# Hybrid mixer with a grouped MoE: how the last two expert blocks reach the output rows

### Which function is being tuned?

```python
x = x + (mixed @ w_out[l])
h = rms_norm(x, norm_ffn[l])
x = x + hier_moe(h, ...)      # 64 experts, each token goes to its top 2
return rms_norm(x, norm_final)
```

### What does the change do?

Block 0 of the last pair isn't scattered any more: its rows stay in `yb[0]`, and a second matrix `picks[0]` adds them on PE, as those of block 1. A second scatter of zeros at the start stands for both blocks' rows in `y_rows`. SP waits only for the scatters of the pair before, and reads tiles 0 and 1 as soon as the last `up` of block 0 has freed their buffers; `gfin` and tiles 2 and 3 follow when its `down` has freed theirs. The identity matmuls go. The choices of tiles 0 and 1 are added by DVE ahead of the last block's rows, those of tiles 2 and 3 by POOL. For tiles 2 and 3 the second half of the scaling is a product with `gfin` on POOL and one with the reciprocal root on ACT. Some semaphores get a second use under a new name (`both_ok`, `rec_ok`, `gained_ok`, `fin2_ok`).

```diff
-        ptok, picks = big[:, 61, :], big[:, 60, :]
+        ptok = big[:, 61, :]
+        picks = [ptok, big[:, 60, :]]
@@ wait_y_out
-                eng.wait_ge(y_out[1], 16 * (r + 1))
+                eng.wait_ge(y_out[1], 16 * (r + 2))
@@ sync
-            for k in range(2):
-                sp.wait_ge(y_out[k], nlast * 16 + 16)
-                sp.sem_inc(passed, 1)
+            sp.wait_ge(y_out[0], nlast * 16)
+            sp.sem_inc(passed, 1)
+            sp.wait_ge(y_out[1], nlast * 16 + 32)
+            sp.sem_inc(passed, 1)
             for i in range(NTT):
+                if i == 2:
+                    sp.wait_ge(down_ok, nlast * 2 + 1)
+                    sp.sem_inc(passed, 1)
+                    sp.dma_start(gfin, I["norm_final"].rearrange("(a d) -> a d", a=1).to_broadcast([P, D])).then_inc(gain_in, 16)
                 for k in range(2):
                     sp.dma_start(fbuf(i, k), yd[T * k + P * i:T * k + P * i + P, :]).then_inc(x_io[i], 16)
-                if i == 2:
-                    sp.dma_start(gfin, I["norm_final"].rearrange("(a d) -> a d", a=1).to_broadcast([P, D])).then_inc(gain_in, 16)
             for i in range(NTT):
                 for h in range(2):
-                    sp.wait_ge(fin_ok, 2 * i + h + 1)
+                    if h and i >= DVT:
+                        sp.wait_ge(fin2_ok, FIN2_OK + i - DVT + 1)
+                    else:
+                        sp.wait_ge(fin_ok, 2 * i + h + 1 - max(i - DVT, 0))
...
@@ gpsimd
-            nc.gpsimd.indirect_dma_start(ydg, bass.IndirectOffsetOnAxis(ap=idxs[:, NBLK - 1:NBLK], axis=0), yb[1], None,
+            for k in range(2):
+                nc.gpsimd.indirect_dma_start(ydg, bass.IndirectOffsetOnAxis(ap=idxs[:, LAST + k:LAST + k + 1], axis=0), yb[1], None,
...
-            scatter(nlast, 0, LAST, None)
+            for i in range(DVT, NTT):
+                pool.wait_ge(x_io[i], 32 + X_PARTS[i])
+                for h in range(2):
+                    hs = slice(D // 2 * h, D // 2 * h + D // 2)
+                    nc.gpsimd.tensor_tensor(fbuf(i, 1)[:, hs], fbuf(i, 1)[:, hs], fbuf(i, 0)[:, hs], ALU.add).then_inc(both_ok, 1)
+            pool.wait_ge(gain_in, 32)
+            for i in range(DVT, NTT):
+                pool.wait_ge(fsum_ok, 4 * i + 4)
+                nc.gpsimd.tensor_tensor(fbuf(i, 0)[:, D // 2:], fbuf(i, 1)[:, D // 2:], gfin[:, D // 2:], ALU.mult).then_inc(gained_ok, 1)
@@ scalar, behind the root of tile i
+                if i >= DVT:
+                    act.wait_ge(gained_ok, GAINED_OK + i - DVT + 1)
+                    act.wait_ge(rec_ok, REC_OK + i - DVT + 1)
+                    x = fbuf(i, 0)[:, D // 2:]
+                    nc.scalar.activation(x, x, ACT.Copy, scale=st[:, 40 + i:41 + i]).then_inc(fin2_ok, 1)
@@ vector
-            sc(picks, ptok, wrap[:, NBLK - 1:NBLK], None, ALU.is_equal)
+            sc(picks[1], ptok, wrap[:, NBLK - 1:NBLK], None, ALU.is_equal)
+            v.settle()
+            sc(picks[0], ptok, wrap[:, NBLK - 2:NBLK - 1], None, ALU.is_equal)
@@ block_, ahead of the wait for the last down
                 if nr is None:
-                    both_choices(0)
+                    for i in range(DVT):
+                        both_choices(i)
@@ last_sum
-                dve.wait_ge(x_io[i], 32 + X_PARTS[i])
                 for j, c in enumerate(LAST_ORDER):
+                    if i >= DVT:
+                        dve.wait_ge(both_ok, BOTH_OK + 2 * (i - DVT) + c // 2 + 1)
@@ last_scale
-                for h in range(2):
+                for h in range(2 if i < DVT else 1):
@@ tensor
+            def picked(i, k, q):
+
+                for g in range(GR):
+                    c = NQ * g + q
+                    last = nc.tensor.matmul(ps[4 * (i % 2) + c][:], picks[k][B * g:B * g + B, P * i:P * i + P], yb[k][B * g:B * g + B, 512 * q:512 * q + 512],
+                                            start=(k == 0), stop=(k == 1), skip_group_check=True)
+                    if k == 1:
+                        last.then_inc(fps_ok, 1)
@@ pair
+                else:
+                    pe.wait_ge(y_ok[0], NQ * r + NQ)
+                    pe.wait_ge(u_ok, 2 * r + 2)
+                    picked(0, 0, 0)
                 gather_hidden(r, 1, first)
+                if not more:
+                    picked(0, 0, 1)
                 down(r, 1, first)
@@ behind the last pair (first_choices and last_block are removed)
+            for i in range(NTT):
                 for q in range(NQ):
+                    if i == 0:
+                        pe.wait_ge(y_ok[1], NQ * nlast + q + 1)
+                    else:
+                        if i > 1:
+                            pe.wait_ge(fsum_ok, 4 * (i - 2) + 2 * q + 2)
+                        picked(i, 0, q)
+                    picked(i, 1, q)
```

More of the change, by code:

```diff
@@ L458, in build @@
         lora_high = big[0:LW + LA, 81, :]
+        both_ok, BOTH_OK = vmu_ok, 1
+        rec_ok, REC_OK = gelu_ok, 1
+        gained_ok, GAINED_OK = lot_ok, 2
+        fin2_ok, FIN2_OK = cen_ok, WT
         U_GLU, U_RMS5, U_LRU, U_RMSL = 0, 4, 5, 13
@@ L847, in scatter @@
                 pool.sem_inc(passed, 1)
-                if after is not None:
-                    scalars(k, after)
+                scalars(k, after)
                 nc.gpsimd.tensor_copy(six[k][:], idxs[:, bass.ds(col, 1)]).then_inc(gcp_ok[k], 1)
-                pool.wait_ge(gcp_ok[k], 2 * r + 1 if after is None else 2 * r + 2)
+                pool.wait_ge(gcp_ok[k], 2 * r + 2)
                 pool.sem_inc(passed, 1)
@@ L864, in _ @@
             pool.wait_ge(xz_ok, 3)
[L865 to L866 removed]
+            for k in range(2):
+                nc.gpsimd.indirect_dma_start(ydg, bass.IndirectOffsetOnAxis(ap=idxs[:, LAST + k:LAST + k + 1], axis=0), yb[1], None,
+                                             bounds_check=2 * T * GR - 1, oob_is_err=False).then_inc(y_out[1], 16)
             nlast = pool.value_load(rowi[0:1, P:P + 1], min_val=NE // 2 - 1, max_val=NBLK // 2 - 1)
@@ L1193, in _ @@
                     act.wait_ge(fsum_ok, 4 * i + 3 + h)
-                    nc.scalar.activation(fbuf(i, 0)[:, D // 2 * h:D // 2 * h + D // 2], fbuf(i, 1)[:, D // 2 * h:D // 2 * h + D // 2], ACT.Square,
+                    nc.scalar.activation(fbuf(i - DVT * h if i >= DVT else i, 0)[:, D // 2 * h:D // 2 * h + D // 2], fbuf(i, 1)[:, D // 2 * h:D // 2 * h + D // 2], ACT.Square,
                                          accum_out=st[:, 48 + 2 * i + h:49 + 2 * i + h]).then_inc(fss_ok, 1)
@@ L2033, in _ @@
             block_(nlast, 1, None, None)
-            for i in range(1, DVT):
-                both_choices(i)
             v.settle()
             def last_sum(i):
-                dve.wait_ge(x_io[i], 32 + X_PARTS[i])
                 for j, c in enumerate(LAST_ORDER):
+                    if i >= DVT:
+                        dve.wait_ge(both_ok, BOTH_OK + 2 * (i - DVT) + c // 2 + 1)
                     y1 = fbuf(i, 1)[:, 512 * c:512 * c + 512]
@@ L2049, in last_scale @@
                 dve.wait_ge(frs_ok, i + 1)
-                v.do(nc.vector.reciprocal(st[:, 40 + i:41 + i], st[:, 36 + i:37 + i]))
+                ins = nc.vector.reciprocal(st[:, 40 + i:41 + i], st[:, 36 + i:37 + i])
+                if i < DVT:
+                    v.do(ins)
+                else:
+                    v.tell(ins, rec_ok, REC_OK + i - DVT + 1)
                 v.settle()
-                for h in range(2):
+                for h in range(2 if i < DVT else 1):
                     x = fbuf(i, 1)[:, D // 2 * h:D // 2 * h + D // 2]
                     v.tell(nc.vector.scalar_tensor_tensor(out=x, in0=x, scalar=st[:, 40 + i:41 + i], in1=gfin[:, D // 2 * h:D // 2 * h + D // 2],
-                                                          op0=MUL, op1=MUL), fin_ok, 2 * i + h + 1)
+                                                          op0=MUL, op1=MUL), fin_ok, 2 * i + h + 1 - max(i - DVT, 0))
             def last_mean(i):
@@ L2671, in _ @@
             pair(nlast, False, False)
-            def first_choices(i, c):
-                nc.tensor.matmul(ps[4 * (i % 2) + c][:], ident[:], fbuf(i, 0)[:, 512 * c:512 * c + 512], start=True, stop=False, skip_group_check=True)
-            def last_block(i):
+            for i in range(NTT):
                 for q in range(NQ):
[L2678 to L2686, removed]
-                        if i > 1:
[L2688 to L2692, removed]
+                    if i == 0:
+                        pe.wait_ge(y_ok[1], NQ * nlast + q + 1)
+                    else:
+                        if i > 1:
+                            pe.wait_ge(fsum_ok, 4 * (i - 2) + 2 * q + 2)
+                        picked(i, 0, q)
+                    picked(i, 1, q)
 def kernel(**inputs):
```

2 lines of the change are left out of this document (1 added, 1 removed).

### Where does the old version spend its time?

How to read it: one execution, slowest core, us unless ns; L and a number is a source line. 1 busy time by engine, 2 the same in 40 slices (tenths; PEclk the granted TensorE clock), 3 DMA queues, 4 the chain that set the end, 5 groups by cost and what they waited for, 6 DMA issues and landing times.

```text
span 2534.9 us, 32816 instructions
## 1 busy us (share of the span) xinstructions
PE 2319.8 (92%) x13047; PEld 1218.2 (48%) x13047; DVE 836.6 (33%) x1324; ACT 351.7 (14%) x596; POOL 395.4 (16%) x577
## 2 busy tenths in 40 slices
PE   8999999999999999999999898888898988888886
PEld 5443344455588876744444444434443444444442
DVE  5499937434744431411111111111111111111114
ACT  2100023201422222100000000000000000000002
POOL 3366400000032200011111111111011101111010
PEclk9999999999999999999999999999999999999998
DMA  6221221221122145599999999999999999999997
GB/s 190 76 74 34 67 66 55 67 66 61 42 93 77 51 148 212 217 419 424 426 426 426 427 425 425 426 427 426 425 426 428 425 425 426 427 425 427 424 426 320
DMA packets 143252, 714.63 MB, mean 282 GB/s; under 512 B 33768, under 2 KB 92972, under 8 KB 99788
## 3 DMA queue, kind: packets, MB, share of 16 engines
q1 hardware_dynamic: 115688, 691.09, 66.6%
q0 software_dynamic: 18432, 16.83, 2.0%
q10 hardware_dynamic: 9060, 5.68, 0.8%
HBM read 718.11 MB, written 45.61 MB: 301 GB/s over the span
## 4 chain that ended last, share of the span: by engine, by line
PE 44%; DMA 41%; DVE 11%; issue 2%; ACT 1%; POOL 0%; SPq 0%; DVEq 0%; ACTq 0%; POOLq 0%
DMA big<-in_moe_w 39%; PE ps L2277 12%; PE ps L2619 11%; PE ps L2331 5%; DVE big L1242 5%; PE ps L2648 3%; PE ps L2501 2%; PE ps L2421 1%; DVE big L1374 1%; DVE big L1373 1%; PE ps L2633 1%; PE ps L2406 1%; DMA big<-y_rows 1%; DVE big L1411 1%; PE ps L2081 1%
## 5 line engine op out<-in xcount | busy, mean ns | idle before, releaser
L2619 PE MATMUL ps<-big 128*64 128x384 f32 x4096 | 695.7, 494 | 108.0 <-DMA big<-in_moe_w 100.0
L2619 PEld LDWEIGHTS ps<-big 128*64 128x64 f32 x4096 | 297.3, 138 | 513.4 <-issue 379.2
L2277 PE MATMUL ps<-big 128*128 128x512 f32 (+1 forms) x1184 | 517.8, 596 | 1.6 <-ACT big L942 1.6
L2648 PE MATMUL ps<-big 128*64 128x512 f32 x1536 | 382.1, 651 | 52.2 <-DVE big L2016 52.2
L2277 PEld LDWEIGHTS ps<-big 128*128 128x128 f32 (+1 forms) x1184 | 223.4, 190 | 286.0 <-issue 283.9
L2012 DVE TENSOR_SCALAR big<-ps,scal 128x384 f32<-128x384 f32 x64 | 39.6, 618 | 706.5 <-PE ps L2619 706.5
L2648 PEld LDWEIGHTS ps<-big 128*64 128x64 f32 x1536 | 113.7, 148 | 272.9 <-issue 212.0
L2023 DVE SCALAR_TENSOR_TENSOR big<-ps,scal,big 128x512 f32<-128x512 f32 x128 | 90.2, 747 | 380.4 <-PE ps L2648 380.4
L2331 PE MATMUL ps<-big 128*128 128x256 f32 x768 | 182.5, 387 | 2.4 <-DMA big<-in_w_out 1.3
L2331 PEld LDWEIGHTS ps<-big 128*128 128x128 f32 x768 | 140.7, 190 | 27.0 <-issue 4.8
L842 POOL COPY scal<-slots 128x3 f32 (+1 forms) x64 | 11.9, 186 | 905.9 <-DVE big L2023 886.7
(11 more groups left out here) (408 smaller groups left out, 1708.3 us busy)
## 6 DMA issues: line engine op xcount, KB each, us to landing
big<-in_moe_w SPq DMA_DIRECT2D x191, 3072.0 KB, 38.5
big<-in_w_in SPq DMA_DIRECT2D x18, 2048.0 KB, 8.3
big<-in_w_out SPq DMA_DIRECT2D x8, 1024.0 KB, 5.9
big<-y_rows SPq DMA_DIRECT2D x8, 1024.0 KB, 13.1
big<-in_x SPq DMA_DIRECT2D x4, 1024.0 KB, 8.6
big<-in_w_out SPq DMA_DIRECT2D x8, 512.0 KB, 7.2
big<-in_x SPq DMA_DIRECT2D x16, 256.0 KB, 2.8
big<-in_w_out SPq DMA_DIRECT2D x1, 4096.0 KB, 15.1
```

The lines of the kernel that those rows point to most:

```text
L2277: last = nc.tensor.matmul(ps[n % 2][0:wd, :], ring[s % 2][:, k, c:c + wd], hT[:, k, :], start=(k == 0), stop=(k == NC - 1))
L2619: last = nc.tensor.matmul(ps[2 + w][B * g:B * g + B, 0:FF], xT[k][:, j, B * g:B * g + B], W13[k][w][:, NJ * g + j, :], start=(j == 0), sto ...
L2648: last = nc.tensor.matmul(ps[5 + q][B * g:B * g + B, :], hid[k][:, m, :], W2[k][:, m, 512 * n:512 * n + 512], start=(m == 0), stop=(m == F ...
```

### What were the times without the change?

| what | value |
|---|---|
| median of 3 runs | 2537.16 us (2535.9 to 2538.07) |
| the profiled execution's own time | 2536.68 us |
| its span | 2534.9 us |
| PE busy | 2319.8 us (92% of the span) |
| DVE, ACT, POOL busy | 836.6, 351.7, 395.4 us |
| DMA | 714.63 MB, 282 GB/s over the span |

### What happened to the run time?

Run time stayed within half a per cent, up by 0.26%.

The changed kernel takes 2544.29 us in the median, 2542.5 to 2546.01 in 8 runs, and the kernel before 2537.23, 2535.9 to 2538.74 in 8 runs beside it. The ratio is 1.0026 with an interval of 1.0017 to 1.0034: slower, by 7.06 us or 0.26%. The forecast of 2541.0 is 3.3 short, and the time lies outside the forecast's own range of 2538.5 to 2542; it stands at the upper end of rival 1. The profiled execution has a span of 2541.7, 6.8 more than before.

The account below looks back on a forecast made before the run. Weight landing bounds the whole span and stays; behind it a DVE chain bounds the tail. -0.5 + 3.5 + 0.75 = +3.75 on 2536.68 gives 2540.4, stated as 2541 for the median; own range 2538.5 to 2542, chance 0.36.

Parts of the forecast that it names:

- rival 1: In the tail, POOL holds the port for whole instructions, scalings losing 4.4 to 6.9: 2541.8 to 2544.3 us, chance 0.31.
- What bounds the tail: The tail is a DVE chain that begins when the last block's rows can be finished and ends with a store.
- When the reads land: Reads queued behind w2 land at the late end: tile 0 at 2497.3, tile 1 at 2502.25; even hand-over 5.3 earlier.
- rival 2: Engines pack the reads, so tile 1 lands 3 to 5 earlier: 2536 to 2538 us, chance 0.16.
- rival 4: SP issues the early reads late, tile 1 landing at 2505.8 as before: 2544 to 2545 us, chance 0.05.
- The last rows and PE: First piece of last rows at 2504.46, a loss of 1.4; tile 1's sum ends at 2513.9, loss then 0.9.
- DVE's chain without POOL: From scale 0 to sum 3 in the tail, without POOL hindering: sum 3 can start 0.5 us ahead.
- POOL in DVE's way: POOL's sums and products stretch scalings 0 and 1 by 1.7 times, 1.75 each: 3.5 us together.
- signs of being wrong: Last pieces right behind `down`, scalings at 1.24 throughout, PE at full clock from `down`, or POOL adds over 3 us.
- The end: Behind sum 3: second store waits 1.24 more, halved scaling gains 0.5, so the end is 0.75 later.
- At nothing: Second compare for `picks` and second scatter of zeros cost nothing; if the scatter cost, at most 1.2 us.
- rival 3: Reads packed, POOL hinders little and PE's clock stays up: -5 to -7, 2530 to 2532 us, chance 0.12.

Follow-up runs that it names:

- e9_all_pe: e4_order with the second choices of tiles 0 and 1 added on PE too instead of DVE: 2538.97 us, ratio 1.0006 to the kernel before.
- e7_late_reads: e4_order with the reads of tiles 0 and 1 held back until `down` of block 0 is done: 2533.69 us, ratio 0.9983.
- e4_order: e3_no_pool with tile 1's choices added behind sum 0 instead of ahead of the last block's rows: 2533.3 us, ratio 0.9985.
- e8_order_only: The changed kernel with only tile 1's choices moved behind sum 0, GpSimd and ACT keeping all their work: 2540.77 us, ratio 1.0012.
- e3_no_pool: The changed kernel without POOL work in the tail: PE adds second choices of tiles 2 and 3, DVE scales both halves: 2540.05 us, ratio 1.001.
- e6_dummy_sets: e4_order with six unneeded memsets of 128x2048 on GpSimd in the tail, which nothing waits for: 2533.25 us, ratio 0.9984.
- e5_dummy_adds: e4_order with six unneeded additions of 128x1024 on GpSimd, reading `gfin`, which nothing waits for: 2541.64 us, ratio 1.0014.

### Why was the prediction right or wrong?

**What bounds the tail**: a chain of DVE that starts with the last rows and ends with a store. Right; e9_all_pe shows how near PE is behind it.

**When the reads land**: right. Less the 0.64 tile 0 landed at 2497.1 and tile 1 at 2502.0, forecast 2497.3 and 2502.25: the late end of the bound, so rival 2 is out. So is rival 4: SP issued these reads at 2469.47, and tile 1 landed 3.1 before its 2505.8 (after the 0.64). In e7_late_reads the place behind the weights set the landing, not the hour of issue.

**The last rows and PE**: right. The first piece came at 2504.2 and sum 1 ended at 2513.7 (forecast 2504.46 and 2513.9), with PE at half its clock as assumed. The step named a loss of 1.4; by e4_order the order as a whole gave away 6.75 with GpSimd idle in the tail (by e8_order_only 3.5 with it at work), most of which I did not see as avoidable.

**DVE's chain without POOL**: -0.5 forecast, about -0.75 measured: sum 1 ended 0.74 later, 0.43 was won between it and scale 0 and 1.05 ahead of sum 3. My reading of before had left out one of DVE's waits, 0.88 for ACT's root of tile 0 at 2513.93; the 0.43 comes from there.

**POOL in DVE's way**: this is the term that was mis-sized. I took 3.5 from the mean stretch of 1.7; the rows give 3.75 (scale 0), 1.66 (scale 1) and 0.40 (the mean of tile 0, which I had not counted), 5.8 in all. The mechanism was that of rival 1, whose bounds of 4.4 to 6.9 hold it; the wide range held the time through that rival, to which I had given 0.31, and not through the forecast. One of my signs of being wrong, a POOL addition over 3 us, also came (3.34), but sum 3 did not wait for it. The trace of before had the mechanism to be read. In the earlier trace rows the end of L1374 pointed to a whole instruction; so does that of L1373, with a row that I had left out:

```profile
234.54 1.49 POOL L742 TENSOR_TENSOR big<-big 128x512 f32<-128x512 f32 x1
```

POOL's L742 ended at 236.03, and DVE's L1373 (235.16 + 1.95 = 237.11) 1.08 behind it, as L1374 ended 1.09 behind L744. The 1.7 was only the average of two waits that began at other places within POOL's work. A wait for a whole instruction has no stretch that can be carried over.

**The end**: +0.75 forecast, 1.10 measured: the store term 1.35 (forecast 1.24), the halved scaling -0.25 (forecast -0.5). Most of the difference lies between ACT's last square, which ends at 2535.09, and the last scaled half at 2535.94: 0.85, where I had put 0.62.

**At nothing**: open. The issue of w2 was 0.64 later in this profile, but among the changed kernel and its variants, which are alike up to there, it wanders by 5.5, so the price of the second scatter of zeros can't be read; it wasn't tried by itself. The terms that the runs explain, -0.75 + 5.8 + 1.1, make 6.15; that the time came out at the very upper end of rival 1 is partly this 0.64, which no term foresaw.

**Clock**: rival 3's clock came true for `down` alone. To keep it through tile 0's sums PE needed the last rows sooner, which e4_order gave it: there the granted clock was 1.00 from 2498 to 2508, and in e3_no_pool 0.50 from 2504 to 2510.

### What carries over to other kernels?

Ahead of moving work to GpSimd, list VectorE's operations with two operands in SBUF that fall into the same time, tiny ones too, and charge each the rest of GpSimd's current instruction; the memsets of e6_dummy_sets, which only write, cost nothing that the runs can tell. Ahead of putting a wait for late data into an engine's order, look at who is queued behind it: here the early reads, with the removed scatter that allows them, brought the whole kernel about 4 us, but only once GpSimd was out of the way and their second half was no longer waited for ahead of the last rows. The version that does both, e4_order, is the fastest design here: 2533.3 and 2533.7, some 4 us below the kernel before and 11 below the changed one.

### What did the runs show that I had not expected?

An operation of one column was held 0.40 in the changed kernel and 2.08 in e5_dummy_adds; the size of an operation doesn't protect it. Neither engine is preferred in these traces: they alternate, and in the changed kernel GpSimd's 2.36 became 3.34 when it was its turn to wait. GpSimd's memsets next to the same scaling left it at 2.48.
